# Prompt attention of a hybrid decoder step: scores and probabilities over 192 of 256 key columns

## The chip, the core and the metric

The kernel runs on one core of a Trainium2 chip. A core has five engines with instruction queues of their own: TensorE (PE, its weight loads shown as PEld), VectorE (DVE), ScalarE (ACT), GpSimd (POOL) and SyncE (SP, which here only issues DMAs). They order themselves by semaphores. The metric is the device time of one execution in microseconds; before the change the median of three runs is 2295.7 us (2293.32 to 2296.13).

## The reference: what is computed

One inference step of a two-layer decoder trunk, for a prompt of 1,024 tokens behind 16 meta tokens and for 8 samples of 4 new tokens. Layer 0 mixes by sliding-window attention, layer 1 by an mLSTM, and each has a squared-ReLU MLP of width 4,096. All of it is fp32. The change lies in the prompt's attention: 16 query heads share 4 key/value heads of 64 columns, a query sees keys at a distance of 0 to 128, and each head has a learned sink.

```
s = einsum(qg, k) * hd**-0.5 + rel_bias(dist)
mask = (dist >= 0) & (dist <= WINDOW) & key_valid
s = where(mask, s, -inf);  m = max(max(s), sink)
p = exp(s - m);  den = sum(p) + exp(sink - m)
o = einsum(p / den, v)
```

A block of 128 queries looks at a band of 256 keys, the block before and its own. Of that band the first 64 queries see nothing in the last 64 keys (they lie ahead) and the last 64 queries see nothing in the first 64 keys (they lie further back than 128). These are the two masked quarters: each is 64 queries by 64 keys.

## The kernel before, in words

**Stages.** The weights stream through a ring while PE multiplies: QKV projection (units 0 to 11), prompt attention, sample attention, output projection, MLP, mLSTM, its output, second MLP. Every product of weights is done in three passes of fp32r halves (hi and lo). The QKV stage of one unit is 8 chunks of 9 matmuls; PE's order is written out by hand, and small pieces of other work ("sides") are put between its chunks. Every engine has its own hand-written order too.

**The beginning.** SP loads the prompt (`load_x`), saves x to HBM in two parts (`x_save`), and between them, at r = 1, issues a list of small loads, `small`: gains, the sinks, gate weights. The four loads of the sinks copy, for each of the 128 partitions, four floats of one 16-float table, in runs of two floats. All SP's DMAs go into one queue (q1). On DVE, `first_units_dve` waits for the whole list (L767) before it makes `nsinks`, then drains the value projection (`first_drain_dve`), then, when both parts of x are saved (L775), scales the first key unit over the place of x, copies the bias line (L779) and splits squares (`hsq_lo_dve`). On PE, `first_units_pe` runs the third unit's groups with sides: the first turn of the values (`qkv_side_pe(0, 0)`, L849) waits for the drain, the second (L703) for the bias line's copy, the third for DVE's copy of the first turn. The bias of all heads is read from HBM in 8 DMAs (`bias_read`), and DVE waits for them just before the first softmax.

**The attention stage.** There are 4 steps (4 heads each) of 9 blocks: block 0 is the meta tokens (16 queries, 16 keys), block 1 the first prompt block (128 queries, 144 keys), blocks 2 to 8 are full. A (step, block) is a group n, 36 in all. Per full group:
- PE `att_scores_pe` (L1089): 4 matmuls of 64 contraction rows by 256 keys into two PSUM banks. An fp32 matmul is two passes, so the trace has 8 instructions, two heads lying in the two row halves of the array.
- DVE `att_softmax_dve` (L1192): 4 instructions that add the bias and take the bound of the row; ACT `att_exp_act` (L1212): 4 exponentials with a sum, and one for the sink (L1215); POOL and DVE make the reciprocal of the denominator, POOL scales the probabilities (L1235).
- PE `att_transpose_pe` (L1108): 8 turns of 128 by 128 into banks 4 and 5; ACT `att_pT_act` (L1245): one copy of 128x1024 out of both banks.
- PE `att_values_pe` (L1131): 4 matmuls of 128 keys by 64 value columns by 256 (two heads in the two column halves), 8 instructions; DVE `att_o_dve` splits the result.

`att_pe` works on pairs of groups, in this order: turn n-4, scores n and n+1, turn n-3, values n-5 and n-4, so that four groups are under way. A turn waits for the copy of the turn before (`pT_ready`, one count a group). Two sides also belong here: `turns_pe` turns the second half of the values during groups 2 to 8, and at groups 18 and 22 DVE and POOL do work for the sample attention in between (`spread_dve`, `sample_bias_pool`).

Of the kernel before, what the change touches and what calls it, by code (L numbers as in the profile page):

```python
# [166 lines left out]
def build(nc, a, out, scratch):  # L167

    with ExitStack() as ctx:
# [55 lines left out]
        vT = at("vT", R6, [P, TP])  # L225

# [373 lines left out]
        def diag_pool(pool):  # L600

            for c in range(TILES):
# [5 lines left out]
                if c == NBLK:  # L608
                    pool.wait_ge(norm_acc, NBLK)
                elif c == 0:  # L610
                    pool.wait_ge(ident_in, 16)
                    pool.wait_ge(rel_one, 2)
# [51 lines left out]
        def line_pe(pe):  # L664
            pe.wait_ge(line_in, 32)
            pe.wait_ge(rel_one, 2)
# [162 lines left out]

        def qkv_side_pe(pe, u, g):  # L830
# [60 lines left out]
        def qkv_side_dve(dve, u, groups=range(3)):  # L891
            for g in groups:
# [7 lines left out]
                else:  # L900
# [4 lines left out]
                    n, tiles = (P, 4) if g < 2 else (LAST, 1)  # L905
# [10 lines left out]
        def qkv_dve(dve):  # L916
            for u in range(2, 12):
# [12 lines left out]
                if u == V_UNITS + 1:  # L930
                    dve.wait_ge(v_taken, 3)
                    nc.vector.tensor_copy(v_meta[:, 0:P], v_tok[SAMPLE:LAST, NBLK, 0:P]).then_inc(vmeta_done, 1)
# [7 lines left out]
        def turns_pe(pe, n):  # L940

            bank = 6 + n % 2
            if V_TURNS <= n < CACHE_TURNS:
                t0 = 2 * (n - V_TURNS)
                for i, t in enumerate(range(t0, min(t0 + 2, TILES))):
                    nr = x_rows(t)
                    nc.tensor.transpose(ps[0:nr, bank, 2 * BLK + P * i:2 * BLK + P * i + P], vT[:, t * P:t * P + nr],
                                        ident)
# [6 lines left out]
        def turns_dve(dve, n):  # L955

            src = ps[:, 6 + n % 2, 2 * BLK:4 * BLK]
            if V_TURNS <= n < CACHE_TURNS:
                t0 = 2 * (n - V_TURNS)
                nr, tiles = (P, 2) if t0 + 2 <= NBLK else (LAST, 1)  # L960
# [8 lines left out]
        def last_meta_dve(dve):  # L969
            dve.wait_ge(v_taken, V_TAKEN)  # L970
            nc.vector.tensor_copy(v_meta[:, P:2 * P], v_tok[SAMPLE:LAST, NBLK, P:2 * P]).then_inc(vmeta_done, 1)

        def caches_v(sp):
# [5 lines left out]
            sp.dma_start(out[3][0, 0].rearrange("s h d -> s (h d)"), v_tok[:, NBLK - 1, :]).then_inc(kv_out, 16)  # L979
            for b in range(NB):  # L980
                sp.dma_start(out[5][0, b, WIN - NS:WIN].rearrange("s h d -> s (h d)"),
                               v_tok[NS * b:NS * b + NS, NBLK, :]).then_inc(kv_out, 16)
# [17 lines left out]
        bias_in = sem("bias_in")  # L1000
        rel_one = sem("rel_one")
# [7 lines left out]
        def head_of(step, k):  # L1009

            return 8 * (step // 2) + 4 * (k // 2) + 2 * (step % 2) + k % 2
# [9 lines left out]
        def bias_read(sp):  # L1021
# [15 lines left out]
        prob = [at(f"prob{i}", (R4, R4 + 4096, R5, R1 + 29216)[i], [P, 4, 2 * BLK]) for i in range(P_BUFS)]  # L1037
        probT = at("probT", WHI + 4096 * (10 % 4), [P, 2, 4, 2, BLK])
        probT_3 = at("probT_3", WLO + 4096 * (11 % 4), [P, 4, 2, BLK])
        prob_m = at("prob_m", R0 + 36768, [META, 4, META])  # L1040
        prob_1 = at("prob_1", WLO + 4096 * (10 % 4), [P, 4, 2 * BLK])
# [15 lines left out]
        def prob_of(n, rows, k, cols):  # L1057

            if n == 0:
                return prob_m[rows, k, cols.start - BLK:cols.stop - BLK]  # L1060
            return (prob_1 if n == 1 else prob[p_buf(n)])[rows, k, cols]

        def probT_of(n):

            return probT_3[:, :, :, :] if n % 3 == 2 else probT[:, n % 3, :, :, :]

        def block_of(n):

            step, b = divmod(n, TILES)
            if b == 0:  # L1070
                return (COL_M, META), (0, None, 0), BLK, BLK + META, step
            col = BLK * (b - 1)
# [2434 lines left out]
```

## Time and profile before

| what | value |
|---|---|
| median of three runs | 2295.7 us |
| the profiled execution's own time | 2293.78 us |
| its span in the trace | 2292.0 us |
| PE busy | 2272.5 us, 99% of the span |
| DVE, ACT, POOL busy | 1325.5, 789.0, 499.5 us |
| DMA | 151.29 MB, 66 GB/s over the span |
| granted TensorE clock, mean | 0.999 |

The span runs from the first instruction to the last; 1.8 us of the execution lie outside it. Times in the views below are microseconds from the span's start. The first 57 us are the load of the prompt and units 0 to 2, the QKV units go to 175, prompt attention to 289. Matmuls are pipelined: a matmul's length is its latency, and the pace is read from start to start.

### The profile page before, as it was taken

The page shows a single profiled execution, that of the slowest core. Times are in us where ns is not written, and L with a number is a line of the kernel's source. Part 1 is how long each engine was busy: PE and PEld are TensorE (multiplying, and loading weights), DVE is VectorE, ACT ScalarE, POOL GpSimd, SP SyncE. Part 2 cuts the span into 40 slices and gives each one's busy share as a digit, 9 for nine tenths or more (in the row PEclk, how much of TensorE's full clock was granted, in tenths as well). Part 3 has the DMA queues.
Part 4 walks back from the last instruction along what each step waited for, and adds up shares of the span by engine and source line. Part 5 has one row for each costly group of instructions (what it writes and reads, how often), then busy time and mean ns, then how long its engine had stood idle before and what let it go on. Part 6 is the DMA issues. An engine that isn't in the chain of part 4 may idle for free.

```text
span 2292.0 us, 39997 instructions
## 1 busy us (share of the span) xinstructions
PE 2272.5 (99%) x15517; PEld 2217.6 (97%) x15517; DVE 1325.5 (58%) x2081; ACT 789.0 (34%) x1608; POOL 499.5 (22%) x547
## 2 busy tenths in 40 slices
PE   8999999999999999999999999999999999999999
PEld 8996699999999999999999998899999999999999
DVE  6447734667667567575723324655766756757743
ACT  6458822423323323223410014523332332332312
POOL 1005600323323223220000003211331322322300
PEclk9999999999999999999999999999999999999999
DMA  8613030111111111121231126441111111111122
GB/s 229 87 38 99 11 105 1 56 54 40 46 55 46 46 55 37 55 71 49 97 77 38 37 84 178 145 153 34 47 47 56 43 48 55 37 55 55 37 65 76
DMA packets 181507, 151.29 MB, mean 66 GB/s; under 512 B 34861, under 2 KB 171017, under 8 KB 181244
## 3 DMA queue, kind: packets, MB, share of 16 engines
q1 hardware_dynamic: 178460, 137.06, 20.9%
q0 software_dynamic: 2720, 12.56, 1.8%
q8 instruction: 74, 1.21, 0.2%
q10 hardware_dynamic: 224, 0.23, 0.0%
q14 instruction: 29, 0.24, 0.0%
HBM read 126.76 MB, written 24.53 MB: 66 GB/s over the span
## 4 chain that ended last, share of the span: by engine, by line
PE 95%; ACT 2%; DVE 1%; DMA 1%; SPq 1%; issue 0%; POOL 0%; DVEq 0%; POOLq 0%
PE ps L2066 19%; PE ps L2063 19%; PE ps L2062 19%; PE ps L341 8%; PE ps L345 8%; PE ps L342 8%; PE ps L357 3%; PE ps L364 2%; ACT prob L1212 1%; PE ps L1108 1%; PE ps L1131 1%; DMA scratch_x<-x 1%; PE ps L2692 1%; PE ps L1530 1%; PE ps L1531 1%; PE ps L2673 1%
## 5 line engine op out<-in xcount | busy, mean ns | idle before, releaser
L2063 PE MATMUL ps<-h_lo,ring_hi 128*128 128x352 f32 (+2 forms) x1440 | 466.8, 325 | 0.0
L2062 PE MATMUL ps<-h_hi,ring_hi 128*128 128x352 f32 (+2 forms) x1440 | 466.5, 325 | 0.0
L2062 PE MATMUL ps<-f_hi,ring_hi 128*128 128x268 f32 (+1 forms) x1568 | 416.1, 285 | 0.0
L2063 PE MATMUL ps<-f_lo,ring_hi 128*128 128x268 f32 (+1 forms) x1568 | 415.7, 285 | 0.0
L1867 DVE TENSOR_TENSOR x<-x,ps 128x536 f32<-128x536 f32 (+1 forms) x392 | 277.7, 708 | 170.1 <-PE ps L2066 167.3
L2066 PE MATMUL ps<-f_hi,ring_lo 128*128 128x268 f32 (+1 forms) x1568 | 319.2, 285 | 0.0
L2066 PE MATMUL ps<-h_hi,ring_lo 128*128 128x352 f32 (+2 forms) x1440 | 313.1, 325 | 0.0
L2062 PEld LDWEIGHTS ps<-f_hi,ring_hi 128*128 128x128 f32 x1568 | 295.3, 188 | 0.0
L2063 PEld LDWEIGHTS ps<-f_lo,ring_hi 128*128 128x128 f32 x1568 | 294.9, 188 | 0.0
L2062 PEld LDWEIGHTS ps<-h_hi,ring_hi 128*128 128x128 f32 x1440 | 271.4, 188 | 0.0
L2063 PEld LDWEIGHTS ps<-h_lo,ring_hi 128*128 128x128 f32 x1440 | 271.1, 188 | 0.0
L1796 DVE TENSOR_TENSOR f_lo<-act_sq,f_hi 128x536 fp32r<-128x536 f32 (+1 forms) x196 | 206.0, 1078 | 109.7 <-ACT f_hi L1789 109.7
L1735 ACT ACTIVATE ring_hi<-ring_raw 128x256 fp32r<-128x256 f32 x392 | 144.9, 408 | 360.8 <-POOL ring_raw L1758 259.6
L341 PE MATMUL ps<-h_hi,w_hi 128*128 128x358 f32 (+2 forms) x792 | 259.3, 328 | 0.0
L342 PE MATMUL ps<-h_lo,w_hi 128*128 128x358 f32 (+2 forms) x792 | 257.4, 325 | 0.0
L2066 PEld LDWEIGHTS ps<-h_hi,ring_lo 128*128 128x128 f32 x1440 | 247.1, 189 | 0.0
L2066 PEld LDWEIGHTS ps<-f_hi,ring_lo 128*128 128x128 f32 x1568 | 243.7, 188 | 0.0
L1743 DVE TENSOR_TENSOR ring_lo<-ring_raw,ring_hi 128x256 fp32r<-128x256 f32 x392 | 188.6, 484 | 27.0 <-ACT ring_hi L1735 26.6
L1789 ACT ACTIVATE f_hi<-act_sq 128x536 fp32r<-128x536 f32 (+1 forms) x196 | 124.0, 646 | 180.0 <-PE ps L2066 56.8
L1852 DVE SCALAR_TENSOR_TENSOR act_sq<-ps,rstd 128x1074 f32<-128x1074 f32 (+1 forms) x64 | 81.1, 1267 | 158.7 <-PE ps L2066 134.9
L345 PE MATMUL ps<-h_hi,w_lo 128*128 128x358 f32 (+2 forms) x792 | 172.4, 326 | 0.0
L341 PEld LDWEIGHTS ps<-h_hi,w_hi 128*128 128x128 f32 x792 | 149.3, 188 | 1.5 <-issue 0.9
(383 smaller groups left out, 3508.9 us busy)
## 6 DMA issues: line engine op xcount, KB each, us to landing
ring_raw<-in_mlp_w_up SPq DMA_DIRECT2D x60, 512.0 KB, 4.1
ring_raw<-in_mlp_w_down SPq DMA_DIRECT2D x56, 512.0 KB, 3.4
raw<-in_mlstm_w_in SPq DMA_DIRECT2D x12, 1024.0 KB, 5.5
x<-scratch_x SPq DMA_DIRECT2D x8, 537.0 KB, 6.0
scratch_x<-x POOLq DMA_DIRECT2D x1, 4296.0 KB, 12.1
x<-scratch_x SPq DMA_DIRECT2D x8, 528.0 KB, 4.7
x_tok<-in_x_prompt SPq DMA_DIRECT2D x8, 512.0 KB, 7.7
raw<-in_attn_w_qkv SPq DMA_DIRECT2D x16, 256.0 KB, 6.6
```

Of the source, the lines that this page charges most:

```text
L341: nc.tensor.matmul(o, wh, hi[:, k_of, c], start=start, stop=False)
L342: nc.tensor.matmul(o, wh, lo[:, k_of, c], start=False, stop=False)
L345: last = nc.tensor.matmul(ps[:, bank + g, 0:c.stop - c.start], wl, hi[:, k_of, c], start=False, stop=stop)
L1735: nc.scalar.activation(ring_prod(m)[0], raw_block(p, kh, fh), ACT.Copy).then_inc(ring_hi_ready, 1)
L1743: nc.vector.tensor_tensor(lo, raw_block(p, kh, fh), hi.bitcast(F32), ALU.subtract).then_inc(ring_lo_ready, 1)
L1789: nc.scalar.activation(f_hi[:, f, idx, 0:half_cols(layer)], factor_src(layer, f), ACT.Copy).then_inc(fac_hi, 1)
L1796: nc.vector.tensor_tensor(f_lo[:, f, idx, 0:h], factor_src(layer, f), f_hi[:, f, idx, 0:h].bitcast(F32), ALU.subtract).then_inc(fac_lo, 1)
L1852: nc.vector.scalar_tensor_tensor(out=view(act_sq[j % 2][:, :]), in0=ps[:, b:b + 3, 0:w], scalar=0.0, in1=mlp_rstd(layer), op0=ALU.max, op1 ...
L1867: nc.vector.tensor_tensor(o, o, ps[:, b:b + 2, 0:h // 2], ALU.add).then_inc(added, 1)
L2062: nc.tensor.matmul(o, wh, hi[:, c], start=start, stop=False, skip_group_check=chained)
L2063: nc.tensor.matmul(o, wh, lo[:, c], start=False, stop=False, skip_group_check=chained)
L2066: last = nc.tensor.matmul(ps[:, banks + g, 0:c.stop - c.start], wl, hi[:, c], start=False, stop=stop, skip_group_check=chained)
```

## The change

The scores of a full block are computed for 192 columns in each row half: 128 keys that all 128 queries see in part (half of the block before, half of the own), and one "edge" of 64 keys for each half of the queries. The layout of a head's scores is the main 128 columns and the edge's 64; the order of heads within a step changes with it, and so the bias, sinks and probability layouts. Softmax, exponential and scaling work on 192 columns. The probabilities are turned in 6 turns (4 main into bank 4; 2 of edges, two heads at once, into bank 5), copied by two ACT copies of 512 and 256 columns, each with its own count of `pT_ready` (two a group). The values are one product over the main 128 keys and four over the edges.

The main keys of a block straddle two value tiles, so the values are stored shifted by 64 tokens, with the sample and meta tokens in the free part of tile 0 (`vT_0`, built by three POOL copies in `v_edge_pool`, once for each half of the heads), and a second copy with the row halves exchanged, `v_nat`, is moved by two SP DMAs a half (`v_cross`). Block 1 has 48 and 64 unseen columns, filled by matmuls with a constant. The sinks are loaded in 8 DMAs instead of 4, the bias in 16 instead of 8, one more DMA stores the last values. What is computed stays the same.

The core of the diff:

```diff
             gp, ip = divmod(s, 2)
-            small += [(sinks[:, 4 * s:4 * s + 4].rearrange("p (a b) -> p a b", a=2),
-                       bass.AP(a["attn_sinks"].tensor, 8 * gp + 2 * ip, [[0, P], [4, 2], [1, 2]]))]
+            small += [(sinks[:, 4 * s + 2 * i:4 * s + 2 * i + 2],
+                       bass.AP(a["attn_sinks"].tensor, 8 * gp + 2 * ip + i, [[0, P], [4, 2]])) for i in range(2)]
...
+        def v_edge_pool(pool, half):
+
+            if half:
+                pool.wait_ge(vt_ready, 3)
+                pool.wait_ge(out_free, V_LAST + 1)
+            else:
+                pool.wait_ge(out_free, 1)
+            nc.gpsimd.tensor_copy(vT_0[:, 0:LAST], vT[:, COL_S:T])
+            nc.gpsimd.tensor_copy(vT_0[:, LAST:HD], vT[:, COL_M:T])
+            nc.gpsimd.tensor_copy(vT_0[:, HD:P], vT[:, 0:HD]).then_inc(pool_made, 1)
+
...
-                src = vT
+                if g == 0:
+                    pe.wait_ge(pool_made, 3)
                 for t in range(4 * g, min(4 * g + 4, TILES)):
-                    n = x_rows(t)
-                    last = nc.tensor.transpose(ps[0:n, side_bank(s), (t % 4) * P:(t % 4) * P + P],
-                                               src[:, t * P:t * P + n], ident)
+                    last = turn_v(t, ps[:, side_bank(s), (t % 4) * P:(t % 4) * P + P])
...
+        def v_cross(sp, gp):
+
+            if gp == 0:
+                sp.wait_ge(v_taken, 3)
+                sp.wait_ge(t_done, 2)
+            else:
+                sp.wait_ge(v_taken, V_TAKEN)
+            sp.dma_start(v_nat[0:HD, gp, :, :], v_tok[HD:P, 0:NBLK, gp * P:gp * P + HD]).then_inc(att_in, 16)
+            sp.dma_start(v_nat[HD:P, gp, :, :], v_tok[0:HD, 1:NBLK + 1, gp * P + HD:gp * P + P]).then_inc(att_in, 16)
...
             for p0 in range(0, P, COPIES):
-                sp.dma_start(bias[p0:p0 + COPIES, :, :],
-                             line_src(BLK - 1 - p0, [[LINE - 1, COPIES], [BLK * LINE, QH], [1, 2 * BLK]])
-                             ).then_inc(bias_in, 16)
+                c0, e0, e_src = (0, 3 * HD, 0) if p0 < HD else (HD, 0, 3 * HD)
+                for to, src, w in ((c0, c0, 3 * HD), (e0, e_src, HD)):
+                    sp.dma_start(bias[p0:p0 + COPIES, :, to:to + w],
...
         def att_scores_pe(pe, n):
...
+            qc, nq, step, b = block_of(n)
             gp, ip = divmod(step, 2)
+            if n == 1:
+                pe.wait_ge(pool_made, 4)
             if n >= 2:
                 pe.wait_ge(s_taken, n - 1)
...
+            for k in range(4):
+                rows = slice(HD * (k % 2), HD * (k % 2) + HD)
+                lhsT = q[rows, 4 * gp + 2 * ip + k // 2, qc:qc + nq]
+                if b == 0:
+                    last = nc.tensor.matmul(scores_of(n, k)[0:nq, 0:nq], lhsT, kn[rows, gp, qc:qc + nq],
+                                            start=True, stop=True)
+                    continue
+                o = scores_of(n, k)[:, main_at(k):main_at(k) + BLK]
+                if b == 1:
+                    nc.tensor.matmul(o[:, 0:HD - META], ones[rows, :], unseen[rows, 0:HD - META], start=True, stop=True)
+                    nc.tensor.matmul(o[:, HD - META:HD], lhsT, kn[rows, gp, COL_M:COL_M + META], start=True, stop=True)
+                    nc.tensor.matmul(o[:, HD:BLK], lhsT, kn[rows, gp, qc:qc + HD], start=True, stop=True)
+                else:
+                    nc.tensor.matmul(o, lhsT, kn[rows, gp, qc - HD:qc + HD], start=True, stop=True)
+            if b:
+                for half, kc in enumerate((qc - BLK, qc + HD)):
+                    for k in range(4):
+                        rows = slice(HD * (k % 2), HD * (k % 2) + HD)
+                        qs = slice(HD * half, HD * half + HD)
+                        o = scores_of(n, k)[qs, edge_at(k):edge_at(k) + HD]
+                        if kc < 0:
+                            nc.tensor.matmul(o, ones[rows, qs], unseen[rows, :], start=True, stop=True)
+                        else:
+                            last = nc.tensor.matmul(o, q[rows, 4 * gp + 2 * ip + k // 2, qc:qc + BLK][:, qs],
+                                                    kn[rows, gp, kc:kc + HD], start=True, stop=True)
...
         def att_transpose_pe(pe, n):
...
+            qc, nq, step, b = block_of(n)
             pe.wait_ge(prob_ready, n + 1)
             if n >= 1:
...
+                pe.wait_ge(pT_ready, 2 * n - 1)
             for k in range(4):
...
+                pr = prob_of(n, k)
+                if b:
+                    pr = pr[:, main_at(k):main_at(k) + BLK]
+                last = nc.tensor.transpose(ps[0:nq, 4, BLK * k:BLK * k + nq], pr, ident[0:nq, 0:nq])
+            if b:
+                pe.wait_ge(pT_ready, 2 * n)
+                for i in range(2):
+                    e = 2 * SEEN * i + BLK
+                    last = nc.tensor.transpose(ps[:, 5, BLK * i:BLK * i + BLK], prob_all(n)[:, e:e + BLK], ident)
             last.then_inc(t_done, 1)
 
         def att_values_pe(pe, n):
...
+            qc, nq, step, b = block_of(n)
...
+            pe.wait_ge(pT_ready, 2 * n + 1)
+            if n in (1, 2 * TILES + 1):
+                pe.wait_ge(att_in, 16 * 16 + (32 if n == 1 else 64))
+            o = ps[:, 6 + n % 2, 0:2 * BLK].rearrange("p (i s) -> p i s", i=2)
+            own = probT_of(n)[:, 0:4 * BLK].rearrange("p (k s) -> p k s", k=4)
+            edge = probT_of(n)[:, 4 * BLK:6 * BLK].rearrange("p (i s) -> p i s", i=2)
+            for par in range(2):
+                rows = slice(HD * par, HD * par + HD)
+                cols = slice((2 * gp + par) * HD, (2 * gp + par) * HD + HD)
+                if b == 0:
+                    last = nc.tensor.matmul(o[rows, :, 0:nq], v_meta[:, cols], own[0:nq, par:4:2, 0:nq],
+                                            start=True, stop=True)
+                else:
+                    nc.tensor.matmul(o[rows, :, :], v_tok[:, b - 1, cols], own[:, par:4:2, :], start=True, stop=False)
+            if b:
+                pe.wait_ge(pT_ready, 2 * n + 2)
+                for half in range(1 if b == 1 else 0, 2):
+                    for par in range(2):
+                        rows = slice(HD * par, HD * par + HD)
+                        cols = slice((2 * gp + par) * HD, (2 * gp + par) * HD + HD)
+                        qs = slice(HD * half, HD * half + HD)
+                        if half == 0:
+                            v = v_nat[rows, gp, b - 2, :] if par == 0 else v_tok[rows, b - 2, cols]
+                        else:
+                            v = v_tok[rows, b, cols] if par == 0 else v_nat[rows, gp, b - 1, :]
+                        last = nc.tensor.matmul(o[rows, :, qs], v, edge[rows, :, qs], start=False, stop=half == 1)
...
         def att_pT_act(act, n):
...
+            qc, nq, step, b = block_of(n)
             act.wait_ge(t_done, n + 1)
             if n >= 3:
                 act.wait_ge(pv_done, n - 2)
...
+            if b:
+                nc.scalar.activation(probT_of(n)[:, 0:4 * BLK], ps[:, 4, :], ACT.Copy).then_inc(pT_ready, 1)
+                nc.scalar.activation(probT_of(n)[:, 4 * BLK:6 * BLK], ps[:, 5, 0:2 * BLK], ACT.Copy
+                                     ).then_inc(pT_ready, 1)
             else:
...
+                src = ps[0:nq, 4, :].rearrange("p (k s) -> p k s", k=4)[:, :, 0:nq]
+                dst = probT_of(n)[0:nq, 0:4 * BLK].rearrange("p (k s) -> p k s", k=4)[:, :, 0:nq]
+                nc.scalar.activation(dst, src, ACT.Copy).then_inc(pT_ready, 2)
...
+                    v_cross(sp, 0)
                     sample_loads(sp)
+                    v_cross(sp, 1)
```

## Rows read from the trace of the kernel before

**Rows 1.** The page's part 4: shares of the chain of waits by engine.
```profile
PE 95%; ACT 2%; DVE 1%; DMA 1%; SPq 1%; issue 0%; POOL 0%; DVEq 0%; POOLq 0%
```

**Rows 2.** SP's timeline, 28 to 36 us: start, length of issue, line, transfer.
```profile
28.80 2.13 SPq L3342 DMA_DIRECT2D sinks<-in_attn_sinks  x4
...
33.31 1.18 SPq L550 DMA_DIRECT2D scratch_x<-x  x1
```

**Rows 3.** DMA view of 33 to 39 us, then of 40 to 42 us.
```profile
DMA packets 678, 0.01 MB, mean 1 GB/s; under 512 B 678, under 2 KB 678, under 8 KB 678
...
DMA packets 1415, 0.33 MB, mean 166 GB/s; under 512 B 1170, under 2 KB 1415, under 8 KB 1415
```

**Rows 4.** DVE's timeline, 39 to 50 us; idle time and releaser in brackets.
```profile
42.11 0.17 DVE L768 TENSOR_SCALAR nsinks<-sinks 128x16 f32<-128x16 f32 x1 [2.86 <-DMA wg_raw<-in_mlstm_w_gate]
...
47.49 1.28 DVE L514 SCALAR_TENSOR_TENSOR kn<-ps,rstd 128x1074 f32<-128x1074 f32 x1 [2.62 <-DMA scratch_x<-x]
48.69 0.54 DVE L779 COPY line<-ps 16x384 f32<-16x384 f32 x1
```

**Rows 5.** PE's timeline, at 50 us.
```profile
49.92 0.27 PE L849 MATMUL ps<-cst,vT 128*128 128x128 f32 x1
```

**Rows 6.** PE's timeline from 179 us; the clock of 180 to 183.
```profile
179.38 1.39 PE L1108 MATMUL ps<-cst,prob 128*16 128x128 f32 x8 [2.24 <-POOL prob L1235]
180.70 3.28 PE L1089 MATMUL ps<-kn,q 64*128 64x256 f32 x16
183.91 0.30 PE L1131 MATMUL ps<-probT,v_meta 16*64 16x32 f32 x4
...
180.00:183.00 3.00, 3.00 (x16) 0.50 1.10 349
```

**Rows 7.** ACT's timeline, 217 to 221 us.
```profile
217.75 0.49 ACT L1212 ACTIVATE prob<-prob,stat 128x256 f32<-128x256 f32 x1
...
219.81 1.00 ACT L1245 ACTIVATE probT<-ps 128x1024 f32<-128x1024 f32 x1
220.72 0.49 ACT L1212 ACTIVATE prob<-prob,stat 128x256 f32<-128x256 f32 x1
```

**Rows 8.** Groups by line and shape, 176 to 280 us: busy us, mean ns.
```profile
L1212 ACT ACTIVATE prob<-prob,stat 128x144 f32<-128x144 f32 x12 | 4.8, 403 | 0.0
...
L1249 ACT ACTIVATE probT<-ps 128x512 f32<-128x512 f32 x4 | 2.3, 570 | 0.0
```

**Rows 9.** PE's timeline of one pair of groups, 215 to 221 us.
```profile
215.02 1.06 PE L1108 MATMUL ps<-cst,prob 128*128 128x128 f32 x8
216.02 2.00 PE L1089 MATMUL ps<-kn,q 64*128 64x256 f32 x16
217.99 1.07 PE L1108 MATMUL ps<-cst,prob 128*128 128x128 f32 x8
218.98 1.95 PE L1131 MATMUL ps<-probT,v_tok 128*64 128x256 f32 x16
220.96 0.41 PE L1108 MATMUL ps<-cst,prob 128*128 128x128 f32 x2
```

**Rows 10.** PE's timeline of small matmuls, at 253 and 282 us.
```profile
252.62 0.41 PE L1092 MATMUL ps<-kn,q 64*128 64x16 f32 x4
...
253.62 1.13 PE L1089 MATMUL ps<-kn,q 64*128 64x256 f32 x8
...
281.69 0.66 PE L1421 MATMUL ps<-kcT,q_big 128*64 128x128 f32 x8
282.17 0.38 PE L1421 MATMUL ps<-kn,q_big 128*64 128x32 f32 x8
282.38 0.64 PE L1421 MATMUL ps<-kcT,q_big 128*64 128x128 f32 x8
```

**Rows 11.** First values of group 1; landing of a small SBUF move.
```profile
188.78 0.65 PE L1131 MATMUL ps<-probT,v_meta 16*64 16x256 f32 x4
...
sw<-sw_s SPq DMA_DIRECT2D x4, 4.0 KB, 2.4
```

More of the change, by code:

```diff
@@ L1036, in build @@
         SPREAD_AT, BUILD_AT = NG // 2, NG // 2 + 4
-        prob = [at(f"prob{i}", (R4, R4 + 4096, R5, R1 + 29216)[i], [P, 4, 2 * BLK]) for i in range(P_BUFS)]
-        probT = at("probT", WHI + 4096 * (10 % 4), [P, 2, 4, 2, BLK])
-        probT_3 = at("probT_3", WLO + 4096 * (11 % 4), [P, 4, 2, BLK])
+        SEEN = BLK + HD
+        prob = [at(f"prob{i}", (R4, R4 + 4096, R5, R1 + 29216)[i], [P, 4 * SEEN]) for i in range(P_BUFS)]
+        probT = [at(f"probT{i}", o, [P, 6 * BLK]) for i, o in enumerate(
+            (WHI + 4096 * (10 % 4), WHI + 4096 * (11 % 4), WLO + 4096 * (11 % 4)))]
         prob_m = at("prob_m", R0 + 36768, [META, 4, META])
-        prob_1 = at("prob_1", WLO + 4096 * (10 % 4), [P, 4, 2 * BLK])
+        prob_1 = at("prob_1", WLO + 4096 * (10 % 4), [P, 4 * SEEN])
+        v_nat = at("v_nat", WLO + 4096 * (10 % 4), [P, 2, NBLK, HD])
+        unseen = at("unseen", R0 + 35232, [P, HD])
         at_s = at_c + 352 + 2048
@@ L1055, in p_buf, with prob_all, prob_of, probs_of @@
             return (0, 1, 3, 2)[n % P_BUFS]
-        def prob_of(n, rows, k, cols):
+        def prob_all(n):
+            return prob_1 if n == 1 else prob[p_buf(n)]
+        def prob_of(n, k):
+            if n % TILES == 0:
+                return (prob_m if n == 0 else prob[p_buf(n)][0:META, 0:4 * META].rearrange("p (k s) -> p k s", k=4)
+                        )[:, k, :]
+            return prob_all(n)[:, SEEN * k:SEEN * k + SEEN]
+        def probs_of(n):
             if n == 0:
-                return prob_m[rows, k, cols.start - BLK:cols.stop - BLK]
-            return (prob_1 if n == 1 else prob[p_buf(n)])[rows, k, cols]
+                return prob_m[:, :, :]
+            if n % TILES == 0:
+                return prob[p_buf(n)][0:META, 0:4 * META].rearrange("p (k s) -> p k s", k=4)
+            return prob_all(n)[:, :].rearrange("p (k s) -> p k s", k=4)
@@ L1063, in probT_of, with main_at, edge_at, scores_of @@
         def probT_of(n):
-            return probT_3[:, :, :, :] if n % 3 == 2 else probT[:, n % 3, :, :, :]
+            return probT[n % 3][:, :]
+        def main_at(k):
+            return HD * (k % 2)
+        def edge_at(k):
+            return BLK * (1 - k % 2)
+        def scores_of(n, k):
+            return ps[:, 2 * (n % 2) + k % 2, 2 * BLK * (k // 2):2 * BLK * (k // 2) + SEEN]
+        def bias_of(n, step, k):
+            h = head_of(step, k)
+            if n % TILES == 0:
+                return bias[0:META, h, BLK:BLK + META]
+            return bias[:, h, 0:SEEN] if k % 2 else bias[:, h, HD:HD + SEEN]
@@ L1123, in att_values_pe @@
                 pe.wait_ge(vmeta_done, 2)
-            pe.wait_ge(pT_ready, n + 1)
-            for part, (t, nk) in enumerate(((pt, npk), (b - 1 if b else None, nq))):
-                for par in range(2):
-                    cols = slice((2 * gp + par) * HD, (2 * gp + par) * HD + HD)
-                    o = ps[HD * par:HD * par + HD, 6 + n % 2, 0:2 * BLK].rearrange("p (i s) -> p i s", i=2)[:, :, 0:nq]
-                    v = v_tok[:, t, cols] if t is not None else v_meta[:, cols]
-                    if nk:
-                        last = nc.tensor.matmul(o, v, probT_of(n)[0:nk, 2 * par:2 * par + 2, part, 0:nq],
-                                                start=part == 0 or npk == 0, stop=part == 1)
+            pe.wait_ge(pT_ready, 2 * n + 1)
@@ L3396, in _ @@
                     att_scale_pool(pool, n - 1)
+                if n == 3:
+                    v_edge_pool(pool, 1)
                 if n == BUILD_AT:
```

126 lines of the change are left out of this document (52 added, 74 removed).

## The prediction

> **What bounds the kernel now.** I read the chain of waits first: PE carries 95% of it [rows 1], and PE is busy 99% of the span. So a change matters where it shortens PE's own work or lets PE wait. The diff touches two stretches, and I read each by the timelines.
>
> The first is the beginning. SP issues the four sinks loads from 28.80 us, 2.13 us for the four, and the second part of x's save at 33.31 [rows 2], all in queue q1. What the reader is to see is the pace: from 33 to 39 us the 16 DMA engines finish 678 packets at 1 GB/s, which is 113 packets/us; as soon as the gate weights pass, from 40 to 42 us, it is 1170 small packets in 2 us, 585/us [rows 3]. The four sinks loads are 4 x 128 x 2 = 1,024 pieces of 8 bytes, and 1,024/113 = 9.1 us: they alone fill the queue from about 31 to 40 us. DVE stands behind them: it waits 2.86 us for the list at 42.11, and 2.62 us for the save of x, which releases it at 47.49; the bias line's copy starts at 48.69 and ends at 49.23 [rows 4]. PE's second turn of the values starts at 49.92 [rows 5], 0.69 us after the copy that it has to wait for. So PE has only 0.7 us of slack against that queue.
>
> The second is prompt attention. A pair of groups takes PE 5.94 us from turn to turn: turn 1.00, scores of two groups 1.97, turn 0.99, values of two groups 1.98 to the next turn [rows 9], with no idle time in brackets. ACT takes 2.97 us for a group (217.75 to 220.72), 5.94 for two, with its copy of 1024 columns 0.91 from start to start [rows 7]. So PE and ACT run at the same pace and either can be the limit.
>
> **The change part by part.**
>
> *Sinks in 8 loads.* The bytes stay; the runs become 4 bytes, so the pieces become 8 x 128 x 2 = 2,048. At the pace shown, 1,024 more pieces take 1,024/113 = +9.1 us. Four more issues of 0.53 us [rows 2] lie beside that transfer, since the queue is behind anyway. Everything later in q1 moves by 9.1: list, save of x, key unit to 56.6, line copy's end to 58.3. PE's turn would be at 49.9 and is held to about 58.4; less the slack of 0.7 it loses 8.4 there, and the third side follows a DVE copy that starts later still, with no slack left, so I take the whole 9.1. After it comes the QKV stage, where PE is the bound and gives nothing back. The other end is the pace of the gate weights' pieces: 1,024/585 = 1.75 us, less slack 0.7, is +1.0 [rows 3]. I take 9.1, since it is the same table, the same destination and the same queue.
>
> The page "DMA: Bandwidth & Descriptors" of the Trainium skill, section "Why small descriptors are slow (HBM only)", puts the price of a small piece down to a fixed overhead of about 3 cycles a packet; by it 1,024 more pieces would be nearly free and the sum would lose the 9 us. The pace in [rows 3] does not agree: pieces of one kind pass five times slower than those of another.
>
> *The clock.* Where PE idles it may lose its clock: after an idle of 2.24 us before 179.38, with only 16-column turns, the granted clock of 180 to 183 us is 0.50, that is the lower level of 1.2 GHz, and 16 score passes last from 180.70 to 183.91, 3.2 us [rows 6], where at full clock they take 1.97 [rows 9]. A hole of 8 to 9 us between 48 and 58 us should do the same at least once: +0.9, rounded down from 3.2 - 1.97 = 1.2, since matmuls after the hole are dense; ends 0 and 2 x 1.2 = 2.4.
>
> *Bias in 16 loads.* Same bytes, 8 more issues of about 0.53 us = 4.3 us of SP [rows 2]. They are issued during the QKV stage, and DVE needs them only after 175 us. The weights behind them run ahead of a PE that is 99% busy. I take 0; if that cover is gone, up to +4.3.
>
> *Values shifted.* The first three POOL copies (128 columns in all) stand where PE already waits because of the sinks; the second three come at group 3 on a POOL that is busy 22%. I take 0; no row shows a POOL copy of that kind, and bounded by ACT's copy of 512 columns at 0.57 us each [rows 8] they are 1.7 us a time if nothing covers them. The moves of `v_nat` wait for the second attention turn and so start near 181 us; a small move inside SBUF lands 2.4 us later, the values of group 1 run at 188.78 [rows 11], so there are some 5 us in hand: 0, and one for one if that is used up. SP holds the sample loads behind that wait; they are first used by the sample attention, tens of us later at the earliest. The extra store of values costs nothing on PE.
>
> *Softmax on 192 columns.* An exponential is 0.49 us for 256 columns [rows 7] and 0.403 for 144 [rows 8]: (0.49 - 0.403)/112 x 64 = 0.05 saved on each of 4. The copies: 512 columns take 0.57 busy [rows 8] against 1.00 for 1024 [rows 7], about 0.09 of each overlapping the next, so 512 + 256 come to 0.48 + 0.26 = 0.74 for 0.91. ACT's group is 2.97 - 0.20 - 0.17 = 2.60, a pair 5.2. DVE and POOL shrink too. So ACT falls behind PE as a limit, and PE's own work decides.
>
> *PE's pair.* Turns: 8 passes take 1.00, so 0.11 each plus 0.10 when the shape changes; 6 take 0.76, with the second wait 0.78. Two: 1.56. Scores, main part: 8 passes of 128 columns take 0.48 where two lie side by side [rows 10], so 0.50 a group. Edges: 16 passes of 64 columns on quarters of the array. Side by side two by two a pair of passes costs 0.12 for 128 columns and 0.05 for 32 [rows 10], so 0.06 for 64: if all four quarters run at once, 4 x 0.06 + 0.12 for the change = 0.36 a group; if only two do, 8 x 0.06 + 0.12 = 0.60. No row shows four. In block 1 sixteen passes of two heads start within 1.00 us (252.62 to 253.62) and passes of one half of the array overtake longer ones of the other [rows 10], so I take the first. With 0.10 for the change of shape the scores are 0.96 a group, 1.92 a pair. Values: the same columns as before, 0.99, with one more change: 1.12 a group, 2.24 a pair. Sum 1.56 + 1.92 + 2.24 = 5.72 against 5.94: -0.22 a pair. Of 16 pairs about 15 are full: -3.3. Block 1 (four groups) gains constant fills and edges in place of 1.00 us a group: +0.4 x 4 = +1.6. Together -1.7. Ends: at ACT's pace, 5.2, it is 15 x -0.74 = -11; with halves two by two, 32 groups x 0.24 = 7.7 more, +6.
>
> **Sum.** 9.1 + 0.9 - 1.7 = +8.3 us on the profiled execution's own 2293.78 gives 2302.1. That execution is 1.9 below the median of 2295.7, so on the median's footing it is 2304.0; I put the forecast between, at 2303.
>
> **The rivals.**
>
> *A. The extra pieces are cheap.* They pass like the gate weights: +1.0, no clock loss, attention -1.7, so about 2293 to 2295: no change. For it: bytes are halved in each piece. Against: the count and not the bytes sets 113/us [rows 3].
>
> *B. Attention follows ACT.* PE's stage was in part waiting on ACT and shrinks to 5.2 a pair: 2303 - 9.5 = 2293.5, not slower than before. It decides once a pair takes under about 5.3 us, since 15 x 0.64 = 9.6 then pays for the early loss. For it: equal paces of ACT and PE [rows 7, 9]. Against: PE's rows have no idle time in brackets, and the passes I counted do not fit in 5.2.
>
> *C. The edges run two by two.* 7.7 more: about 2310. For it: heads of one half follow each other in the order written, and no row has four at once. Beside it: the Trainium skill, page "TensorE: Matmul & The Clock Gate", section "Wait — 56ns, not 53.3ns?", gives each matmul a start-to-start of its columns over the clock plus about 2.5 ns; by that, 16 passes of 64 columns in a single line would take about 0.46 (an estimate from that page), between my two cases. [rows 10] show two side by side.
>
> *D. A and B both:* 2303 - 10 - 9.5, about 2284.
>
> **How the numbers follow.** Forecast 0.47, A 0.17, B 0.13, C 0.20, D 0.03. A measurement can tell about 0.2%, 4.6 us, from no change, so the bounds are 2291.1 and 2300.3. Forecast and C are slower but for a tail of the forecast: 0.64. A and B fall mostly within: 0.25. D, and the low halves of A and B: 0.11. The range of 8 in 10 goes from A and B to beyond C: 2292 to 2312; the likeliest case's own range is 2298 to 2308.
>
> **What would show it.** Right: a stretch of 1 GB/s from about 31 to 49 us; the save of x landing near 56.5 and the key unit on DVE there; PE idle between 48 and 58 with clock 0.50 in it; everything of QKV later by 9 to 10; attention pairs of about 5.7 us with PE without idle time and ACT idle some 0.25 a group; the first values not waiting on `v_nat`. Wrong: the list on DVE at 44 or before (A); pairs at 5.2 with ACT without idle time (B); 16 edge passes taking 0.6 (C); PE waiting for weights around the bias loads.

## The result, and the profile after

The changed kernel takes 2306.3 us (median of five runs, 2303.3 to 2309.0) against 2295.7: a ratio of 1.0046, interval 1.0032 to 1.0060, 10.6 us slower. The forecast was 2303, range 2292 to 2312. Its profiled execution took 2303.74 us, where the forecast's sum on that footing was 2302.1; its span is 2301.8 us, 9.8 more than before. Five landmarks on PE's timeline say where that span went; each is the start of the first instruction of its kind.

| PE reaches | before | after | later by |
|---|---|---|---|
| QKV unit 3 | 57.58 | 67.44 | 9.86 |
| first scores | 162.97 | 172.82 | 9.85 |
| output projection | 288.59 | 296.51 | 7.92 |
| first MLP | 390.80 | 400.29 | 9.49 |
| last products (`tokens_pe`) | 2274.47 | 2283.97 | 9.50 |

So 9.86 us are lost in the beginning, nothing in the QKV stage, 1.93 are won in prompt attention (from the first scores to the output projection), 1.57 are lost in the output projection, and nothing changes after it.

**The beginning.** SP's timeline; it answers to [rows 2].
```profile
29.10 4.19 SPq L3441 DMA_DIRECT2D sinks<-in_attn_sinks  x8
...
35.67 10.08 SPq L551 DMA_DIRECT2D scratch_x<-x  x1
```
The DMA view of 36 to 50 us, answering to [rows 3].
```profile
DMA packets 1621, 0.01 MB, mean 1 GB/s; under 512 B 1621, under 2 KB 1621, under 8 KB 1621
```
That is 1621/14 = 116 packets/us, the pace of before (113), for pieces of half the bytes, and it lasts until about 50 us instead of 40. In each single microsecond from 36 to 49 it is 110 to 116 packets, with no break where one load of 256 pieces ends and the next begins. So the time goes with the pieces, and not with the number of loads. DVE's timeline, answering to [rows 4]; idle time and its releaser in brackets:
```profile
52.12 0.18 DVE L769 TENSOR_SCALAR nsinks<-sinks 128x16 f32<-128x16 f32 x1 [12.73 <-DMA wg_raw<-in_mlstm_w_gate]
...
57.34 1.28 DVE L515 SCALAR_TENSOR_TENSOR kn<-ps,rstd 128x1074 f32<-128x1074 f32 x1 [4.00 <-issue]
58.53 0.54 DVE L780 COPY line<-ps 16x384 f32<-16x384 f32 x1
```
The list is 10.01 us later than before, the key unit 9.85, the line's copy 9.84. PE's waits from 46 to 64 us, and the windows around them (stretch, PE busy with its instructions, granted clock, DMA share, GB/s):
```profile
52.95 0.67 PE L646 MATMUL ps<-h_hi,w_hi 128*128 128x358 f32 x1 [5.34 <-DVE vT L743]
59.13 0.66 PE L850 MATMUL ps<-cst,vT 128*128 128x128 f32 x4 [1.38 <-DVE line L780]
62.71 0.30 PE L850 MATMUL ps<-cst,vT 128*64 128x128 f32 x1 [0.62 <-DVE v_tok L927]
```
```profile
48.00:52.00 4.00, 0.00 (x0) 0.85 0.45 103
52.00:56.00 4.00, 3.05 (x11) 0.50 1.18 303
56.00:60.00 4.00, 2.62 (x13) 0.80 0.76 171
```
PE stands still before the turn of the values too: DVE drains the values only behind the list, a place that the prediction did not name. The clock fell while PE stood still and is at 0.50, the lower level of 1.2 GHz, for all of 52 to 56 us, but QKV begins later by the same 9.86 as the key unit on DVE: the slow matmuls ran while PE would have waited anyway.

**Prompt attention.** PE's timeline over turn, values, turn, scores of a full pair, answering to [rows 9]; the values are four products and their edges.
```profile
234.62 0.66 PE L1187 MATMUL ps<-cst,prob 128*128 128x128 f32 x4
...
235.43 0.65 PE L1219 MATMUL ps<-probT,v_tok 128*64 128x256 f32 x4
...
237.76 0.66 PE L1187 MATMUL ps<-cst,prob 128*128 128x128 f32 x4
...
238.57 0.72 PE L1164 MATMUL ps<-kn,q 64*128 64x128 f32 x8
239.21 0.47 PE L1174 MATMUL ps<-kn,q 64*64 64x64 f32 x16
239.62 0.72 PE L1164 MATMUL ps<-kn,q 64*128 64x128 f32 x8
240.26 0.47 PE L1174 MATMUL ps<-kn,q 64*64 64x64 f32 x16
240.67 0.66 PE L1187 MATMUL ps<-cst,prob 128*128 128x128 f32 x4
```
From start to start: turn 0.81, values 2.33, turn 0.81, scores 2.10, together 6.05 us. That is more than the 5.94 of before, in a stage that became shorter. ACT, answering to [rows 7]:
```profile
229.55 0.59 ACT L1343 ACTIVATE probT<-ps 128x512 f32<-128x512 f32 x1
230.03 0.38 ACT L1344 ACTIVATE probT<-ps 128x256 f32<-128x256 f32 x1
230.29 0.46 ACT L1310 ACTIVATE prob<-prob,stat 128x192 f32<-128x192 f32 x1
```
A group takes ACT 2.59 us here (227.70 to 230.29 from one group's first exponential to the next), against 2.97. What explains the shorter stage is PE's idle time. These are PE's waits from 215 us to the end of attention in the kernel before:
```profile
223.92 1.07 PE L1108 MATMUL ps<-cst,prob 128*128 128x128 f32 x8 [0.51 <-ACT probT L1245]
227.16 1.08 PE L1131 MATMUL ps<-probT,v_tok 128*64 128x256 f32 x8 [1.16 <-DVE o_lo L1265]
238.60 1.07 PE L1108 MATMUL ps<-cst,prob 128*128 128x128 f32 x8 [0.17 <-ACT probT L1249]
245.48 1.09 PE L1108 MATMUL ps<-cst,prob 128*128 128x128 f32 x8 [0.59 <-POOL prob L1235]
248.65 1.06 PE L1108 MATMUL ps<-cst,prob 128*128 128x128 f32 x8 [0.81 <-ACT probT L1245]
276.92 1.06 PE L1108 MATMUL ps<-cst,prob 128*128 128x128 f32 x8 [1.03 <-ACT probT L1245]
```
With one of 0.38 at 187.79 they are 4.65 us. Some stand beside the short groups of 16 queries; 1.16 and 0.59 stand where DVE and POOL do the sample attention's work in between, and 1.03 at the end, where there are no more scores to fill the time. (The views give a bracket only to a wait of more than 0.15 us.) After the change PE has one wait in the whole stage, the first turn, and that one stood before too (2.24):
```profile
190.24 0.69 PE L1187 MATMUL ps<-cst,prob 128*128 128x128 f32 x4 [2.12 <-POOL prob L1334]
```
The clock does not enter this comparison: it is low behind that first wait in both kernels, for the same 1.7 us of lost time ([rows 6] before, and the following window after).
```profile
190.00:194.00 4.00, 3.76 (x38) 0.59 0.24 53
```
PE's own work, with these waits and the low clock taken out, went from 117.0 to 119.9 us: turns 6.3 less, scores 5.4 more, values 3.8 more. The page's chain of waits, answering to [rows 1], agrees in one line: ACT has left the chain.
```profile
PE 97%; DMA 1%; DVE 1%; SPq 1%; issue 0%; ACT 0%; POOL 0%; DVEq 0%
```
**The output projection** has the same instructions, and PE is never idle in it. The windows of after, where the sample's small products are done:
```profile
312.00:316.00 4.00, 4.00 (x21) 0.70 0.00 0
316.00:320.00 4.00, 4.00 (x15) 0.50 0.91 327
320.00:324.00 4.00, 4.00 (x25) 0.95 1.03 418
```
and the same place before:
```profile
304.00:308.00 4.00, 4.00 (x24) 0.78 0.12 11
308.00:312.00 4.00, 4.00 (x21) 0.80 0.91 343
```
Clock missing, in full-speed microseconds: 4 x (0.30 + 0.50 + 0.05) = 3.4 against 4 x (0.22 + 0.20) = 1.7. The difference of 1.7 covers the 1.57.

### The profile page after: what moved, and what is told of

Read it like the earlier page. It is cut to its first block, busy times and chain, and to the rows that moved or that the text cites. A ratio compares the mean times of both kernels' runs of the same rounds, so it can differ in the third digit from the quotient of the medians.

```text
span 2301.8 us, 41238 instructions
## 1 busy us (share of the span) xinstructions
PE 2279.9 (99%) x16109; PEld 2225.4 (97%) x16109; DVE 1319.1 (57%) x2081; ACT 778.8 (34%) x1636; POOL 490.8 (21%) x554
## 4 chain that ended last, share of the span: by engine, by line
PE 97%; DMA 1%; DVE 1%; SPq 1%; issue 0%; ACT 0%; POOL 0%; DVEq 0%
PE ps L2165 19%; PE ps L2162 19%; PE ps L2161 19%; PE ps L342 8%; PE ps L346 8%; PE ps L343 8%; PE ps L358 3%; PE ps L365 2%; PE ps L1187 1%; PE ps L1219 1%; PE ps L1231 1%; PE ps L1164 1%; DMA scratch_x<-x 1%; SPq L3441 1%; PE ps L2791 1%; PE ps L1629 1%
```

## The experiments

Each was timed in five or more rounds against the kernel before on the same chip; ratios are to that kernel.

**The sinks alone.** Edit on the kernel before:
```diff
-            small += [(sinks[:, 4 * s:4 * s + 4].rearrange("p (a b) -> p a b", a=2),
-                       bass.AP(a["attn_sinks"].tensor, 8 * gp + 2 * ip, [[0, P], [4, 2], [1, 2]]))]
+            small += [(sinks[:, 4 * s + i:4 * s + 4:2],
+                       bass.AP(a["attn_sinks"].tensor, 8 * gp + 2 * ip + i, [[0, P], [4, 2]])) for i in range(2)]
```


> The kernel before, with one thing changed: the sinks come in 8 loads of 4-byte runs (2,048 pieces) instead of 4 loads of 8-byte runs (1,024 pieces); layout and attention stay. Theory (count of pieces sets the queue's pace): as in the changed kernel, the list lands near 52 us instead of 42, the key unit on DVE starts near 57.3 instead of 47.5, PE idles twice between 47 and 63 us at the lower clock, and the time rises by 9.9 us: ratio 1.0043. Rival (bytes set the pace, and something else in the change delayed the start): list at 42 to 43 us, ratio within 1.0005 of 1.

Measured: 2304.4 us, ratio 1.0046 (1.0033 to 1.0060). DVE's timeline of this run:
```profile
52.63 0.17 DVE L768 TENSOR_SCALAR nsinks<-sinks 128x16 f32<-128x16 f32 x1 [13.19 <-DMA wg_raw<-in_mlstm_w_gate]
...
58.46 1.28 DVE L514 SCALAR_TENSOR_TENSOR kn<-ps,rstd 128x1074 f32<-128x1074 f32 x1 [4.61 <-issue]
```
The one list of loads, put into the kernel before, costs as much as the whole change. Loads and pieces are both doubled here; by the even pace shown above it is the count of pieces that sets the price. In this profile the first scores come 11.6 us late (174.57) and the key unit 10.97: the clock was low a second time, 0.57 from 60 to 64 us, and this time 0.6 us of it was not covered by a wait.

**The change without them.** Edit on the changed kernel; the order of heads moves into the views:
```diff
-            small += [(sinks[:, 4 * s + 2 * i:4 * s + 2 * i + 2], ...
+        small += [(sinks[:, :], bass.AP(a["attn_sinks"].tensor, 0, [[0, P], [1, QH]]))]
...
-                    scalar=nsinks[0:nq, 4 * step + k:4 * step + k + 1], ...
+                    scalar=nsinks[0:nq, head_of(step, k):head_of(step, k) + 1], ...
...
+            own = sinks[0:nq, 8 * gp:8 * gp + 8].rearrange("p (a i c) -> p i c a", a=2, i=2)[:, ip, :, :]
```


> The changed kernel with the sinks in one load of 128 pieces of 64 bytes; the head order is made by the views of DVE's scalar and POOL's add, without a further instruction. Theory: the list no longer holds x's save, the key unit starts before 47 us, PE has no idle time there, and what is left against the kernel before is attention, -1.9 us by the trace of after, and a spell of the lower clock near 315 us that may or may not be longer (0 to +1.6): 2294 to 2296, 9.9 to 11 us under the changed kernel. Rival (the shifted values or the bias's 16 loads hold the start as well): 2300 or more.

Measured: 2293.5 us, ratio 0.9997 (0.9988 to 1.0006), 12.8 us under the median of the changed kernel, and 11 by the two ratios, each to the kernel before on its own chip. DVE's timeline:
```profile
39.30 0.35 DVE L766 TENSOR_SCALAR nsinks<-sinks 128x16 f32<-128x16 f32 x1
...
44.90 1.27 DVE L515 SCALAR_TENSOR_TENSOR kn<-ps,rstd 128x1074 f32<-128x1074 f32 x1
47.63 0.55 DVE L777 COPY line<-ps 16x384 f32<-16x384 f32 x1 [1.46 <-PE ps L666]
```
The list is no longer waited for and the key unit starts 2.6 us earlier than in the kernel before; now the line's copy waits for PE. The rest of the change is worth nothing that this measurement can tell from zero.

**The same load in the kernel before.** The edit is the one above, with that kernel's order of heads.

> The kernel before with the sinks in one load of 128 pieces of 64 bytes, the order of heads made by views. Theory: PE had no idle time behind the 1,024 pieces, since the slack was 0.7 us: within 1 us of before, though the list lands some 8 us earlier. Then the run with one load of the changed kernel against this one is what attention alone is worth. Rival (the queue of before cost PE already): 1 to 3 us faster than before.

Measured: 2295.6 us, ratio 1.0003 (0.9994 to 1.0012). The 1,024 pieces cost PE nothing: the slack was there, 0.7 us of it, and the next 1,024 pieces overran it by nine. Against this run (1.0003) the changed kernel with one load (0.9997) is some 1.4 us faster, but the two intervals overlap: by the times alone the gain in attention is not told from zero.

**Block 1 by kind.** Edit on the run with one load:
```diff
-            for k in range(4):
-                ... (fill, meta keys, own keys of head k)
+            for kind in range(3 if b == 1 else 1):
+                for k in range(4):
+                    ... (this kind of head k)
```


> As the run before it (sinks in one load), and in block 1 the three kinds of score products (fill, meta keys, own keys) run kind by kind over the four heads instead of head by head, so that neighbours lie in different row halves. Theory: the 24 main passes of a block 1, which took 1.74 us in the trace of after because equal row halves followed each other, take 12 steps of some 0.05 to 0.07, about 0.8 us; four such groups give 3 to 4 us: 2290 to 2292. Rival (each small pass has its own price, whoever is its neighbour): no change against the run before it, within 1 us.

Measured: 2291.2 us, ratio 0.9991 (0.9982 to 1.0000). PE's timeline of a block 1 in this run, three kinds, then the edges:
```profile
197.31 0.65 PE L1160 MATMUL ps<-unseen,cst 64*128 64x48 f32 x8
197.79 0.59 PE L1162 MATMUL ps<-kn,q 64*128 64x16 f32 x8
198.22 0.64 PE L1164 MATMUL ps<-kn,q 64*128 64x64 f32 x8
198.80 0.27 PE L1172 MATMUL ps<-unseen,cst 64*64 64x64 f32 x2
```
The three kinds take 0.48, 0.43 and 0.58 us, 1.49 in all, where head by head they took 1.74 (207.64 to 209.38 in the trace of after). The expectation of 0.8 was wrong. Eight passes, two by two, of 16 columns take nearly as long as eight of 48: a pair of passes starts 0.11 to 0.12 us after the pair before it, whatever its columns, and in this kernel's full groups pairs of 128 columns start 0.11 us apart too. So the columns are not what is paid here, and neither is a change from one of these kinds to the next; the rival's price for each small pass is what the trace shows. The 0.05 for a pair of 32 columns in [rows 10] held for weights of 64 columns (128*64), while these have 128 (64*128); no run varies that alone. Head by head the pairs partly came apart, which cost the other 0.25. Four groups at 0.25 are 1 us, and the stage is 1.06 us shorter than in the trace of after, at the same low clock; the rest of the 2.3 measured lies inside the two intervals.

**Fewer changes of shape.** Edit on the run before, first for the scores alone, then for the values as well:
```diff
-                    att_scores_pe(pe, n)
-                    att_scores_pe(pe, n + 1)
+                        for part in range(2):
+                            att_scores_pe(pe, n, part == 0, part == 1)
+                            att_scores_pe(pe, n + 1, part == 0, part == 1)
```


> As the run with one sinks load and block 1 by kind, and in a pair of groups PE runs the main scores of both groups first and then the edges of both. Theory (PE pays some 0.2 us at each change of shape, of which the changed kernel has 10 a pair and the forecast took 0.10): two changes less a pair, scores of a pair 2.10 becomes 1.7 to 1.8, over some 12 pairs 3 to 5 us: 2286 to 2288. Rivals: a change costs 0.1, then 1 to 2 us; or DVE, which now starts a softmax up to 0.65 us later, makes PE wait and eats the gain.

> As the run before it, with the values of a pair ordered likewise: the main products of both groups, then the edges of both. Theory: two changes of shape less again, 2.33 becomes about 2.0 a pair, over 10 to 12 pairs 3 to 4 us more: 2283 to 2285. Rival (the copy of the second group's probabilities is not ready 0.6 us earlier, or the outputs of the first group leave later and hold the next values): no more gain than in the run before it, and idle time of PE in front of the values.

Measured: 2289.8 us, ratio 0.9979 (0.9970 to 0.9988), and 2290.2 us, ratio 0.9977 (0.9968 to 0.9986). The scores of a pair in the first:
```profile
227.45 1.16 PE L1160 MATMUL ps<-kn,q 64*128 64x128 f32 x16
228.54 0.74 PE L1176 MATMUL ps<-kn,q 64*64 64x64 f32 x32
229.22 0.66 PE L1189 MATMUL ps<-cst,prob 128*128 128x128 f32 x4
```
1.77 us instead of 2.10 for the same 48 passes: 0.33 for two changes less, so 0.16 each. The values in the second go from 2.33 to 2.03 (230.84 to 232.87), 0.15 each. The first brings 1.4 us over the run by kind (2.8 by the ratios), less than the 3 to 5 expected; the second brings nothing more. The stage, first scores to output projection, takes 122.63 us by kind, 120.58 with the scores together, 120.50 with the values too. PE's own work did shrink as expected, by 4.0 and another 3.1 us, but its waits grew by 2.0 and another 1.7. In the first, main scores wait 0.70 for DVE's softmax, a turn 0.57 for ACT's copy, and the first turn 2.83 for POOL instead of 2.13: its second rival came true beside the theory. In the second a new wait stands before the values, as its rival had it:
```profile
225.86 0.65 PE L1222 MATMUL ps<-probT,v_tok 128*64 128x256 f32 x4 [0.93 <-DVE o_lo L1381]
```
DVE comes late there from its work for the sample attention. The profile of the second was also at the low clock for longer, 1.3 us more of PE's time. Both versions beat both kernels.

**The chain shortened, PE untouched.** Edit on the kernel before, used as the last column in DVE's, ACT's and POOL's views:
```diff
+        def seen_to(n, k1):
+            return k1 - HD if n >= 6 and n % TILES >= 2 else k1
```


> The kernel before, where from group 6 on DVE, ACT and POOL work on 192 of the 256 columns of a full block (the last 64 columns of the probabilities keep what an earlier group left there: this part of the softmax is left out). PE's instructions, the turns and their copy stay. Theory (of the gain in attention the waits are the larger part: in the trace of before PE idles 4.65 us behind ACT, POOL and DVE after the first turn, in that of after not at all, while PE's own work grew): some 3 to 4.5 us come back without any change on PE, ratio 0.998 to 0.9987, and the pair of full groups stays 5.94. Rival (the waits are set by the turns, their copy and the values on PE): within 1 us of before.

Measured: 2291.4 us, ratio 0.9985 (0.9976 to 0.9994), 3.4 us under the kernel before on that chip, as expected. The stage went from 125.62 to 121.16 us, but part of that is the clock, which fell behind the first wait of before and did not fall here. Windows of before, then of this run:
```profile
178.00:182.00 4.00, 2.62 (x14) 0.74 1.10 328
182.00:186.00 4.00, 4.00 (x32) 0.83 0.97 334
...
178.00:182.00 4.00, 2.40 (x22) 1.00 1.08 314
182.00:186.00 4.00, 2.97 (x28) 1.00 1.07 364
```
The run with the sinks alone has the attention of before and kept its clock too; its stage takes 124.67. Against it the shorter chain is worth 3.5 us: waits of 7.64 us become 4.83, and the other 0.7 are waits too short for a bracket. After the first turn 2.6 us of waits remain (0.94 and 0.68 for DVE, 0.52 and 0.44 for ACT). A pair of full groups on PE in this run, from turn to turn:
```profile
214.18 1.09 PE L1112 MATMUL ps<-cst,prob 128*128 128x128 f32 x8
...
220.03 0.33 PE L1112 MATMUL ps<-cst,prob 128*128 128x128 f32 x1
```
5.85 us, 0.09 less than the 5.94 expected from the rows of before, which held waits too short for a bracket; just behind a longer wait the kernel before has a pair of 5.85 as well (228.18 to 234.03). So the old PE work costs 5.85 a pair and the new 6.05.

**ACT made slow again.** Edits on the run with one load: the sink's exponential in four instructions and the second copy in two; then also both copies in four each.
```diff
-            nc.scalar.activation(esink[0:nq, b3, :], st[:, 2, :], ACT.Exp).then_inc(exp_done, 1)
+            for k in range(4):
+                last = nc.scalar.activation(esink[0:nq, b3, k:k + 1], st[:, 2, k:k + 1], ACT.Exp)
+            last.then_inc(exp_done, 1)
```


> As the run with the sinks in one load, with ACT's work a group lengthened: the exponential of the sink goes in four instructions of one column instead of one of four, and the copy of 256 columns in two of 128. By the rows of after (0.10 from start to start for the sink's exponential, 0.26 for a copy of 256 columns) that is some 0.3 to 0.4 us a group: ACT 2.6 becomes 2.9 to 3.0, near PE's 3.02 a group. PE's instructions stay. Theory (the stage gained because PE no longer waits for the chain over DVE, ACT and POOL, while PE's own work grew from 5.94 to 6.03 a pair): waits come back behind the short groups of 16 queries, +2 to +5 us. Rival (PE's own work alone sets the stage): within 1 us of the run with one load.

> As the run with one sinks load and a slower ACT, with ACT's work lengthened once more: both copies of the probabilities in four instructions each. In that run ACT took 2.92 us a group (233.00 to 235.92), under PE's 3.02, and the result left open whether its waits came back. By its rows (0.155 from start to start for a copy of 128 columns, some 0.11 for 64) ACT now takes about 3.2, over PE's 3.02. Theory (PE waits once the chain's slowest engine takes longer a group than PE's own work): the pair of groups goes from 6.05 to about 6.4, some 0.17 x 32 = 5 to 6 us over the run with one load: 2298 to 2300. Rival (PE's own work sets the stage whatever ACT does): within 1 us of it, 2293 to 2295.

Measured: 2295.1 us, ratio 1.0006 (0.9997 to 1.0015), and 2299.7 us, ratio 1.0023 (1.0014 to 1.0032). The first, at 2.92 us a group, stays below the +2 to +5 expected and its interval overlaps that of the run with one load: not settled by itself. The second settles it. ACT from one group's first exponential to the next in that run:
```profile
232.95 0.48 ACT L1310 ACTIVATE prob<-prob,stat 128x192 f32<-128x192 f32 x1
...
236.12 0.53 ACT L1310 ACTIVATE prob<-prob,stat 128x192 f32<-128x192 f32 x1
```
3.17 us a group against PE's 3.02, the pair from 217.09 to 223.53 takes 6.44, and the time is 6.2 us over the run with one load: within the 2298 to 2300 expected. Not all of the 6.2 is ACT's. In the profiles PE's waits grow by 3.9 us (6.49 against 2.61), most of it for ACT's copies, and the stage holds 3.4 us of low clock that the run with one load does not have, while the output projection lost 1.6 less to it. So about 4.4 us are shown to be ACT's where 5 to 6 were expected, and the agreement of the time is partly luck. PE waits when ACT's group is longer than its own. Before, 2.97 against 5.85/2 = 2.93: ACT was the longer by a hair. After, 2.59 against 3.02: PE is, by far.

**The stage in every profile.** Prompt attention, first scores to output projection, in us: its length, PE's waits in brackets, what PE lost while it worked at the lower clock (half the time that it stood at 0.50), and what is left, PE's own work with waits too short for a bracket.

| run | stage | waits | low clock | left |
|---|---|---|---|---|
| before | 125.62 | 6.89 | 1.7 | 117.0 |
| before, one load | 125.33 | 6.96 | 1.7 | 116.7 |
| before, sinks alone | 124.67 | 7.64 | 0 | 117.0 |
| before, chain shortened | 121.16 | 4.83 | 0 | 116.3 |
| after | 123.69 | 2.12 | 1.7 | 119.9 |
| after, one load | 122.75 | 2.61 | 0 | 120.1 |
| and block 1 by kind | 122.63 | 2.13 | 1.7 | 118.8 |
| and scores together | 120.58 | 4.10 | 1.7 | 114.8 |
| and values together | 120.50 | 5.83 | 3.0 | 111.7 |
| one load, ACT slower | 128.35 | 3.70 | 5.1 | 119.5 |
| one load, ACT slower still | 130.52 | 6.49 | 3.4 | 120.6 |

The last column moves by less than 1 us unless PE's instructions change. Two stages can be compared by their length only where the clock column is the same.

## Why the prediction was right, and where it was not

- *Sinks, +9.1.* Right in mechanism and nearly in size: the list is 10.01 us late on DVE, the key unit 9.85, QKV 9.86, and the first experiment shows it alone. Of the 10.01 us, 0.30 are a later start of the loads (29.10 against 28.80) and 1,024/116 = 8.8 the pieces; some 0.9 in the queue is not accounted for. The place was wider than forecast: PE already waited at 47 us for the drain of the values, which stands behind the list on DVE. Rival A (cheap pieces) is refuted.
- *The clock after the hole, +0.9.* The clock fell as forecast and cost nothing in this profile, since PE was waiting for DVE there; with the sinks alone a second fall cost 0.6. In the total this term stood in, by luck, for the part of the queue's delay that 9.1 had missed.
- *Bias, values, `v_nat`, 0.* Right: QKV takes as long as before, the moves issued at 191.44 and 192.11 land in 2.8 us each, and the first values that read them, at 199.16, show no wait.
- *ACT's group, 2.60.* Right: 2.59.
- *Four quarters at once, 0.36.* Right in kind: 16 edge passes follow in 0.40 to 0.41 (239.21 to 239.62); two by two (0.60) did not happen, so rival C falls. In the trace four of them start within 0.04 us of each other. (The sixteen passes of block 1 that the prediction read in [rows 10] are of four heads, not of two.)
- *The pair on PE, 5.72.* Wrong: 6.05. The columns were counted rightly; the term that was too small is the change of shape, taken as 0.10 from [rows 9], measured as 0.15 to 0.16 a change with the two orderings, and a pair has ten of them instead of four. The baseline was too high as well: 5.94 held small waits, and PE's old work is 5.85.
- *Block 1, +0.4 a group.* Mis-sized: a block 1 takes 2.15 us of scores (207.64 to 209.79) where it took 1.00 [rows 10], +1.15. The 24 small main passes were priced by their columns; two by two they take 0.11 to 0.12 us a pair whatever their columns, and head by head they take 1.74 us in all.
- *PE's rows have no idle time, so PE's own work sets the stage.* The step that failed. The steady pair has no brackets, but the stage has 4.65 us of them behind the first turn, which the prediction did not look for, and the steady pair held small waits besides. After the change they are gone. With DVE, ACT and POOL shortened alone, 3.5 us came back and 2.6 us of waits stayed, so the shorter chain is shown to be most of the cause; whether the rest went by ACT's shorter copies or by PE's longer work was not separated.
- *Attention, -1.7.* The number (measured -1.93) is right by luck, by two errors that cancel: PE's own work grew by 2.8 us where it was to shrink by 1.7, and 4.8 us of waits vanished that were not counted. The rival that attention follows ACT (B) was right in part on what released the stage (ACT, with DVE and POOL) and wrong on where it would stop: at PE's 6.05, not ACT's 5.2.
- *The second clock spell, +1.57,* was not forecast. Over the profiles of this study the output projection takes 102.2 us (before, the same with one load, block 1 by kind, the slower of the two slow ACTs), 103.8 (after, sinks alone, one load, chain shortened, scores together, the other slow ACT) or 105.4 (values together), from its first product to the MLP's; in attention the loss to the low clock goes from 0 to 5.1 us in the same profiles. What chooses between them was not tried.

## What to carry to other kernels

Count the pieces of a small load, not its bytes, and look what stands behind it in its queue: here the same 8 KB in twice as many pieces cost 10 us, and in one load, with the reordering left to the views, nothing. Cutting columns from small matmuls pays only if the number of shape changes does not rise with it, and only down to the price of a pass; group like shapes before dividing work further, and look what the other engines then make PE wait. Before pricing a stage by its steady pace, add up its waits: they show which engine is really the limit. And before comparing a stage between two profiles, compare the granted clock in it.

## What the hardware showed that was not expected

The pieces of the sinks passed at 113 to 116 a microsecond whether they held 8 or 4 bytes, five times slower than the gate weights' small pieces [rows 3]. Their packets fill 5.2% of the DMA engines' time from 36 to 50 us, so the pace is not that of the transfers themselves; what sets it was not tried (all of these pieces are read from one table of 64 bytes). A change of shape between the main products and the edges cost PE 0.15 to 0.16 us. A pair of passes over 128 weight columns took 0.11 to 0.12 us with 16 columns as with 48. The granted clock fell below full in the output projection, near the sample's small products, in the kernel before and after, though the windows show PE busy for 4.00 of 4.00 us; how long it stayed low differed from run to run.
